# Two-layer diffusion trunk: gate product on GpSimd, uneven final stretches, weight loads ahead of pair sums, one sum moved

## The edit

It does five things. The product of the biased gate and u goes from VectorE (in `sgv_gate`) to GpSimd (`gated`, called from `rotated`): VectorE only adds the bias, into RSTD or STG, and GpSimd multiplies; VectorE waits for GpSimd's product of the tile before it writes there again, the rope no longer waits for VectorE's product, and TensorE waits for the last product before the output projection. The final stretches of 256 and 256 columns become 320 and 192. In the last stage VectorE adds the squares of block 6 before the residual of block 7, not after it. The four weight loads of the first gate and up pieces are issued ahead of the pair sum of the third tile that stood before each of them. In the second layer the sum over the third tile's squares (`stat_ffn(2, 20)`) comes behind one projection group.

```diff
--- before.py
+++ after.py
@@ -274,7 +274,7 @@
     dve_nb = count("dve_nb")
     dve_bn = count("dve_bn")
     dve_vn = count("dve_vn")
-    dve_sgu = count("dve_sgu")
+    pool_sgu = count("pool_sgu")
     dve_o = count("dve_o")
     dve_acc = count("dve_acc")
 
@@ -332,7 +332,7 @@
     WO = [(m, t) for t in range(NT) for m in range(8)]
     FO_LAST = [(m, t) for t in range(NT) for m in (6, 7)]
 
-    STRETCH = ((0, 512), (512, 768), (768, 1024), (1024, 1280), (1280, 1536))
+    STRETCH = ((0, 512), (512, 768), (768, 1024), (1024, 1344), (1344, 1536))
     stretch_tile = lambda s: STRETCH[s][0] // 512
     NF = ("nf",)
     NF_BANK = (6, 7, 5, 4, 6)
@@ -383,7 +383,8 @@
 
     def rstd(tag, t):
         if tag == NF and t > 0:
-            return STG[:, (t - 1) // 2, 512 + (t - 1) % 2 * 256:768 + (t - 1) % 2 * 256]
+            lo, hi = STRETCH[t]
+            return STG[:, lo // 512 - 1, 512 + lo % 512:512 + lo % 512 + hi - lo]
         return (RSTD[:], STG[:, 0, 512:1024], STG[:, 1, 512:1024])[t]
 
 
@@ -706,11 +707,11 @@
 
             for t in range(NT):
                 sgv_mm(l, t, (lambda: stat_ffn(1, 18)) if l == 1 and t == 0 else None)
-                if l == 1 and t == 0:
-                    stat_ffn(2, 20)
-                    state["sq"] += 21
                 for half in range(2):
                     group(("p1", l, 0, half, t), ("in", l, 0), half * 128, t)
+                    if l == 1 and t == 0 and half == 0:
+                        stat_ffn(2, 20)
+                        state["sq"] += 21
                 if l == 0 and t == 1:
                     for m in range(4):
                         stat(("n1", 0), m, 2)
@@ -786,6 +787,7 @@
                     turn(l, TURN_AT[g])
 
             mixed = lambda k, t: POOLED[:, k, tile(t)] if k < 2 else HY[:, k, tile(t)] if k < 6 else UT[:, k - 6, tile(t)]
+            e.wait_ge(*pool_sgu.at((l, 1, NT - 1)))
             for g, (m, t) in enumerate(WO):
                 pk = ("out", l, m // 2)
                 key = ("wo", l, m, t)
@@ -1290,7 +1292,6 @@
             cs = slice((t - 1) * 512, t * 512)
             if n >= 2:
                 e.wait_ge(*pool_qk.at(ROTATED[n - 2]))
-            e.wait_ge(*dve_sgu.now())
             e.wait_ge(*act_ln.at(("xb",) + rk))
             e.tensor_tensor(out=TMPF[:, 2 * b, :], in0=PS[:, bk, :], in1=ROPEC[:, cs], op=ALU.mult).then_inc(*psum.empty(key))
             e.wait_ge(*psum.full(("rope",) + rk))
@@ -1394,15 +1395,12 @@
             for j in range(2):
                 key = ("gate", l, t, j)
                 e.wait_ge(*psum.full(key))
-                if dve_sgu.n:
-                    e.wait_ge(*dve_sgu.now())
+                if t > 0:
+                    e.wait_ge(*pool_sgu.at((l, j, t - 1)))
                 biased = (RSTD[:], STG[:, 0, 512:1024])[j]
                 e.tensor_tensor(out=biased.rearrange("p (c n) -> p c n", c=4),
                                 in0=PS[:, psum.bank(key), :].rearrange("p (c n) -> p c n", c=4),
                                 in1=BSG[:, l * 2 + j, :].unsqueeze(1).to_broadcast([128, 4, 128]), op=ALU.add).then_inc(*psum.empty(key))
-                e.wait_ge(*psum.emptied(key))
-                e.wait_ge(*psum.emptied(("u", l, j, t)))
-                e.tensor_tensor(out=UT[:, j, tile(t)], in0=biased, in1=UT[:, j, tile(t)], op=ALU.mult).then_inc(*dve_sgu.up((l, j, t)))
 
         def ev_v(l, c):
             key = ("v", l, c)
@@ -1686,8 +1684,8 @@
             if s > 0:
                 resid_last(6, s)
                 scaled(s - 1, (0,))
+            add_squares(NF, 6, s, 15 + 2 * s)
             resid_last(7, s)
-            add_squares(NF, 6, s, 15 + 2 * s)
             if s > 0:
                 scaled(s - 1, (1,))
         scaled(4)
@@ -1709,8 +1707,19 @@
         def first_ada_piece(j):
             e.dma_start(out=ada_home(j), in_=w_ada[0, j]).then_inc(*ada_first[j - 4].up(j))
 
+        def gated(l, t):
+            for j in range(2):
+                biased = (RSTD[:], STG[:, 0, 512:1024])[j]
+                e.wait_ge(*psum.emptied(("gate", l, t, j)))
+                e.wait_ge(*psum.emptied(("u", l, j, t)))
+                e.tensor_tensor(out=UT[:, j, tile(t)], in0=biased, in1=UT[:, j, tile(t)], op=ALU.mult).then_inc(*pool_sgu.up((l, j, t)))
+
         def rotated(l, i):
+            if i == 3:
+                gated(l, 0)
             for half in range(2):
+                if half == 1 and i in (3, 1):
+                    gated(l, 1 if i == 3 else 2)
                 for t in (1, 2):
                     rk = (l, i, half, t)
                     b = rope_no[rk] % 2
@@ -1755,7 +1764,6 @@
                     for t in range(2):
                         for m in (1, 3, 5, 7):
                             pair_sum(key[1], m, t)
-                pair_sum(key[1], 2 * n + 1, 2)
             if key in (("in", 0, 3), ("in", 1, 7)):
                 l = key[1]
                 if l == 0:
@@ -1798,6 +1806,8 @@
                 e.wait_ge(*psum.full(piece_end[in_slot[i]]))
             e.dma_start(out=RING[:, i, 0:nk * PIECE], in_=src).then_inc(*ring_in[i].up(key))
             in_slot[i] = key
+            if key[0] in ("gate", "up") and key[2] < 2:
+                pair_sum(key[1], 4 * key[2] + 2 * (key[0] == "up") + 1, 2)
 
 
 
```

## The computation

```python
def layer(x, l, cond, rope, ctx_k, ctx_v):
    sh1, sc1, g1, sh2, sc2, g2 = ada_modulation(cond, w_ada[l], b_ada[l])
    h = rms_norm(x, norm1_g[l]) * (1.0 + sc1) + sh1
    p_pool, p_q, p_k, p_v, p_uv = jnp.split(h @ w_in[l], SPLITS, axis=-1)
    y_a = ...    # pooling over windows of 2, 4, 8, 16 and a small product
    if rope is not None:     # latent tokens only
        q1, q2, k1, k2 = (apply_axial_rope(t, *rope) for t in (q1, q2, k1, k2))
    y_b = ...    # differential attention, head norm
    y_c = chunk_spatial_gating(p_uv, sgu_norm_g[l], w_sgu[l], b_sgu[l])
    y = jnp.concatenate([y_a, y_b, y_c], axis=-1) @ w_out[l]
    x = x + g1 * y
    h2 = rms_norm(x, norm2_g[l]) * (1.0 + sc2) + sh2
    gate, up = jnp.split(h2 @ w_ffn_in[l], 2, axis=-1)
    x = x + g2 * ((jax.nn.silu(gate) * up) @ w_ffn_out[l])
    return x, k_cat, v

def chunk_spatial_gating(uv, g_n, w_s, b_s):
    B, L, _ = uv.shape
    u, v = jnp.split(jax.nn.gelu(uv), 2, axis=-1)
    v = layer_norm(v, g_n).reshape(B, L // CHUNK, CHUNK, SGU_GROUPS, SGU_GROUP_DIM)
    v = jnp.einsum('gpq,bnqgc->bnpgc', w_s, v) + b_s.T[None, None, :, :, None]
    return u * v.reshape(B, L, SGU_WIDTH)

y_prompt, y_sample = rms_norm(xp, final_g), rms_norm(xs, final_g)
```

## Where the time went without the edit

| | us |
|---|---|
| median of 3 runs | 1272.26 (1271.68 to 1467.6) |
| the profiled execution, its own time | 1271.4 |
| its span, slowest core | 1269.9 (all cores: 1267.2 to 1269.9) |
| TensorE busy | 1195.3 (94%) |
| VectorE busy | 565.6 (45%) |
| ScalarE busy | 539.3 (42%) |
| GpSimd busy | 192.4 (15%) |
| TensorE's granted clock, slowest core | 0.993 of full speed |

### Profiler output for the unedited kernel

One profiled execution on the slowest core, in us unless ns is written; L12 is line 12 of the kernel. 1 busy time (PEld: TensorE's weight loads), 2 busy tenths in 40 slices (PEclk: granted clock), 3 DMA queues, 4 the chain that ended last, 5 costly groups with the idle time before them and its releaser, 6 DMA issues.

```text
span 1269.9 us, 22414 instructions; the slowest of 8 cores (1267.2 to 1269.9 us)
## 1 busy us (share of the span) xinstructions
PE 1195.3 (94%) x7392; PEld 598.8 (47%) x7392; DVE 565.6 (45%) x1065; ACT 539.3 (42%) x761; POOL 192.4 (15%) x272
## 2 busy tenths in 40 slices
PE   2799989999999999999999999999999999999997
PEld 1354456654444444444445445665444444444445
DVE  0357968766311111212246796866631111112346
ACT  2485689957311111101147567995741111111114
POOL 2011532223010000000010153222300000000000
PEclk9999999999999999999999999999999999999998
DMA  9964254433173543133342424433315232323315
GB/s 179 199 148 84 51 84 87 81 55 58 24 121 64 100 67 67 34 52 55 60 62 55 86 53 77 92 73 63 53 26 89 35 66 41 60 46 50 60 30 199
DMA packets 34187, 94.75 MB, mean 75 GB/s; under 512 B 5536, under 2 KB 11296, under 8 KB 33312
## 3 DMA queue, kind: packets, MB, share of 16 engines
q0 software_dynamic: 24336, 75.41, 35.7%
q1 hardware_dynamic: 9744, 17.91, 4.3%
HBM read 158.22 MB, written 10.49 MB: 133 GB/s over the span
## 4 chain that ended last, share of the span: by engine, by line
PE 76%; ACT 8%; DVE 6%; DMA 5%; issue 4%; POOL 0%; DVEq 0%; ACTq 0%; POOLq 0%; SPq 0%
PE PS L844 29%; PE PS L872 10%; PE PS L803 6%; PE PS L827 6%; ACT ARENA L1058 5%; PE PS L669 5%; PE PS L555 4%; PE PS L882 4%; PE PS L653 2%; PE PS L916 2%; PE PS L571 2%; DMA RING<-w_ada 2%; DMA RING<-w_in 2%; DVE ARENA L1300 1%; PE PS L897 1%
## 5 line engine op out<-in xcount | busy, mean ns | idle before, releaser
L844 PE MATMUL PS<-HY,RING 128*128 128x512 bf16 x1728 | 374.6, 379 | 0.0
L844 PEld LDWEIGHTS PS<-HY,RING 128*128 128x128 bf16 x1728 | 168.8, 98 | 202.9 <-issue 0.8
L1505 DVE TENSOR_TENSOR ARENA<-PS,XB 128x512 bf16<-128x512 f32 x132 | 84.5, 686 | 327.9 <-PE PS L844 270.0
L1073 ACT ACTIVATE XB<-PS 128x512 bf16<-128x512 f32 x132 | 70.7, 596 | 353.1 <-PE PS L844 314.5
L1058 ACT ACTIVATE ARENA<-PS,NBA 128x1024 bf16<-128x1024 f32 x176 | 184.1, 1116 | 14.5 <-PE PS L654 12.9
L954 ACT ACTIVATE SQ<-X 128x512 bf16<-128x512 f32 (+1 forms) x118 | 70.3, 613 | 204.2 <-DVE X L1498 169.3
L1498 DVE SCALAR_TENSOR_TENSOR X<-PS,MOD,X 128x512 f32<-128x512 f32 x90 | 66.9, 748 | 154.7 <-PE PS L882 127.0
L555 PE MATMUL PS<-HY,RING 128*128 128x512 bf16 x528 | 121.8, 379 | 7.3 <-DVE TMPF L1295 4.6
L872 PE MATMUL PS<-ARENA,RING 128*128 128x512 bf16 x576 | 126.3, 379 | 0.7 <-issue 0.5
L669 PE MATMUL PS<-ARENA 128*128 128x129 bf16 x1408 | 108.7, 221 | 2.5 <-DVE TMPF L1436 1.2
L669 PEld LDWEIGHTS PS<-ARENA 128*128 128x128 bf16 x1408 | 80.9, 98 | 37.7 <-issue 35.7
(11 more groups left out here) (171 smaller groups left out, 1261.9 us busy)
## 6 DMA issues: line engine op xcount, KB each, us to landing
RING<-w_ffn_in POOLq DMA_DIRECT2D x44, 512.0 KB, 5.4
RING<-w_ada POOLq DMA_DIRECT2D x36, 512.0 KB, 7.3
RING<-w_in POOLq DMA_DIRECT2D x17, 512.0 KB, 6.6
RING<-w_ffn_out POOLq DMA_DIRECT2D x16, 512.0 KB, 5.4
X<-xin SPq DMA_DIRECT2D x6, 1024.0 KB, 10.2
RING<-w_out POOLq DMA_DIRECT2D x8, 512.0 KB, 7.9
yout<-X SPq DMA_DIRECT2D x8, 512.0 KB, 3.6
ARENA<-w_ada POOLq DMA_DIRECT2D x6, 512.0 KB, 25.5
```

The lines of the kernel that those rows point to most:

```text
L844: ins = e.matmul(PS[:, base + t, :], slot[:, k, jj * 128:jj * 128 + 128], HY[:, k, tile(t)], start=(k == 0), stop=(k == 7))
L1073: e.activation(out=XB[:, b, :], in_=PS[:, psum.bank(key), :], func=AF.Silu).then_inc(*psum.empty(key))
L1505: e.tensor_tensor(out=ACTB[:, j, tile(t)], in0=PS[:, psum.bank(key), :], in1=XB[:, len(ffn_done) % 3, :], op=ALU.mult).then_inc(*psum.empt ...
```

## A guess before measuring

TensorE, busy 94% of the span, was taken to bound the kernel, through its waits and the tail. 3.5 + 0.9 + 0.6 + 0.3 - 0.5 = 4.8 us, 4.3 kept: 1268.0 us, range 1265.0 to 1272.0.

## Timing with the edit

Faster: a run takes 0.5% less time than it did.

| | before | after |
|---|---|---|
| median | 1274.01 us (7 runs, lowest 1271.68) | 1266.77 us (7 runs, lowest 1265.58) |
| ratio to before | | 0.995, 95% interval 0.994 to 0.996 |
| spans of the cores in the profiled run | 1267.2 to 1269.9 us | 1258.1 to 1265.7 us |
| median core span | 1268.3 us | 1262.2 us |
| TensorE busy, slowest core | 1195.3 us | 1195.8 us |

The change makes the kernel 0.5% faster, some 6 us. Three of the executions (1380.08 and 1467.6 us before, 1396.51 us after) fell in a slower state of the chip; the medians above count them, the ratio compares the others (medians 1273.0 and 1266.7 us). The spans of the cores after scatter over 7.6 us, since the first stage, which waits for weights, ends at another time on each core. So what follows compares lengths of stages, from one matmul to another on the same core.

The account below looks back on a forecast made before the run.

Parts of the forecast that it names:

- The product: Projection groups' waits for a PSUM bank freed by the rope product: gate product to GpSimd returns about 3.5 of 4.6 us.
- GpSimd as a new brake: Between halves on GpSimd: the next rope product can wait for one of twelve added products; 0.5 us allowed as loss.
- the way to the slower side: GpSimd's stretched products hold back additions, rope products and TensorE wait, and the tail loses 1 us: about 1275 us.
- Some of it comes back as waits in the attention stage: Attention stage: some of the 4.8 us gain may return as waits, so only 4.3 us was kept.
- The moved sum: Second layer's last sum, waiting 1.1 us for ScalarE to free bank 5: a 3 us group ahead returns 0.9 us.
- The weight loads: Weight load issued before the additions: saves most of a 1.0 us wait, 0.6 us back.
- The tail: Behind the last matmul: shorter final products and addition off the chain, against a longer 320 column product; 0.3 us back.

## Afterwards

### Why the prediction was right in its total and wrong in some terms

The forecast was 1268.0 us, 4.3 us faster than 1272.26 us, in a range of 1265.0 to 1272.0 us; it measured 1266.77 us, and the gain was 0.5%, some 6.3 us. The main cause of the measured outcome is the one that it named: on VectorE, the product of the biased gate and u, with its waits for its own inputs, ran ahead of the rope product that empties a PSUM bank, and TensorE waited for that bank. With the product on GpSimd alone, and all else as before, the kernel took 1266.94 us (0.9956 of before); with the product put back and all else changed it took 1271.82 us (0.9993). That the sum came within some 2 us is in part luck: two of its terms were too small, two gave nothing or a loss, and the two taken off for side effects were guesses, one of which (GpSimd) did not come at all.

- **The product, expected to give 3.5 us back: right in mechanism, undersized.** The prediction took 3.5 of 4.6 us of the listed waits for the rope product and allowed 0.5 us for GpSimd. The stretches from gating to scores fell from 56.1 to 52.4 us and from 53.6 to 50.9 us, 6.4 us. TensorE's wait for the rope product fell by 4.3 us, not by 3.5 (from 4.6 to 0.3 us; less on the three cores whose clock had fallen there, where it had been 2.9 to 3.3 us); its 1.2 us of waits for the maxima that bound the scores, which VectorE takes behind the same products, went too and had not been counted. The saving on VectorE for the first pair was 3.8 - 1.2 = 2.6 us, from the first bias addition to the rope product, where the prediction had said 2 us per pair: waits between dependent instructions left with the product.
- **GpSimd as a new brake, 0.5 us and the way to the slower side: wrong, it cost nothing.** Its twelve products took 1.14 to 1.16 us each, and no engine waited for one. A GpSimd addition beside VectorE's long shifted additions still took 2.7 us (2.8 us before), and the stretches from gating to scores got shorter all the same.
- **Some of it comes back as waits in the attention stage, 0.5 us: so in the second layer, but near nothing over both layers at full clock; the size was not worked out.** On cores whose clock held, the stretch from the first to the last score matmul of the second layer went from 99.6 to 99.9 us, and that of the first layer from 98.6 to 98.3 us. In the second layer two waits for VectorE's results, some 15 us in, grew; core 1 before and core 1 after:

```profile
PE PS L669 <- DVE TMPF L1436: 0.6, 1, 0.6
...
PE PS L639 <- DVE SQ L1362: 0.2, 1, 0.2
```

```profile
PE PS L670 <- DVE TMPF L1434: 0.9, 1, 0.9
PE PS L640 <- DVE SQ L1363: 0.6, 1, 0.6
```

  The medians of that stretch, 99.65 us before and 100.65 us after, differ by more because of the clock. Right behind the later of these waits the granted clock fell, to between 0.5 and 0.6 of full clock as read in slices of 2 us, for some 4 us, on 3 of 8 cores before and on 5 of 8 after, and those cores took 0.7 us longer than the others of their kernel. With the product on GpSimd that happened on 20 of 24 cores (three kernels), with it on VectorE on 7 of 24 (three kernels, one with the product one place later, where the stretch took 99.1 us at full clock). Whether the longer waits are what makes more cores fall isn't shown, nor why VectorE's results come later. ScalarE paces that stage: 88 exponentials of 1.11 us each make 98 us of it.
- **The moved sum, 0.9 us back: wrong, it gave nothing.** Its wait of 1.1 us did go, but the stretch from the layer's first projection matmul to its first gating matmul stayed at 56.4 us (56.35 before). A new wait of 1.2 us stands some 8 us later, where the groups that project to v need a bank that ScalarE empties only behind the norm it had to compute anyway (L983). ScalarE sets the pace there, and TensorE's earlier arrival only moved the wait. With the product on GpSimd alone and the sum left in its place, the stretch took 56.4 us as well. The step that failed is the one that took a wait covered by a group for time won.
- **The weight loads, 0.6 us back: right, undersized.** The first groups of the FFN took 41.9 instead of 42.8 us in the first layer and 41.9 instead of 42.35 us in the second, 1.35 us in all. The wait of 1.0 us that the prediction went by was that of one layer on one core; the other cores had such waits of 0.5 to 1.4 us in all, core 0 in both layers.
- **The tail, 0.3 us back: wrong, it lost 0.25 us** (39.95 to 40.20 us from its first matmul to the end). The final products did fall, from 2.36 to 1.83 us, and the last residual did start 0.8 us behind its matmul. But the prediction counted the addition of squares as part of the chain. It ran beside the square on ScalarE, which ended later, so that taking it away saved nothing (1.20 us before and 1.19 us without it, from the last residual to the last sum), while putting it ahead of the residual made that and its square late in an earlier stretch too, a wait of 0.6 us between matmuls. With stretches of 256 and 256 columns and the new order the stage took 40.25 us: the sizes of the stretches themselves made 0.05 us.

Whether the gain needs GpSimd was tried as well. With the product on VectorE one place later, behind each of the next two rope products, the kernel took 1267.59 us (ratio 0.9962, 0.9946 to 0.9978, which overlaps the 0.994 to 0.996 of the change); in the stretches themselves it kept 2.5 of 3.7 us (on cores at full clock) and 1.8 of 2.7 us. The place in the order, with the waits that go with it, is the larger part, VectorE's load the smaller.

### What to carry to other kernels

When one engine empties the banks of another, what counts first is not how busy it is (here about a third of the effect) but what stands ahead of the emptying instruction in its order (the other two thirds); work whose result is needed much later goes behind it, and on another engine if one has room. A wait that is gone is not yet time won: look for the engine that paces the stage, and measure the stage from end to end, not the wait. And before taking an instruction off a chain, check that none beside it ends later: here the addition ended before the square that the last sum needed as well. Compare the length of a stage on cores with the same clock: a median over cores can move by 0.7 us because more of them had a stretch of lower clock.

### What the runs showed of the hardware that had not been expected

**The same product took 0.69 or 1.24 us on VectorE, and it was GpSimd that decided.** In the kernel before, four of the twelve products began while GpSimd was in the midst of an addition and took 1.23 or 1.24 us; the other eight took 0.69 us. Two additions beside such a product took 2.50 us together, 1.25 us each as ever. In the kernel with the product deferred, VectorE's product began first: it took 0.68 us all twelve times, and a GpSimd addition that started inside it took 1.58 us. Core 2 (start, us, instruction):

```profile
116.25 0.68 DVE L1409 TENSOR_TENSOR ARENA<-RSTD,ARENA 128x512 bf16<-128x512 f32 x1
116.48 1.58 POOL L1727 TENSOR_TENSOR ARENA<-TMPF 128x512 bf16<-128x512 f32 x1 [11.78 <-DVE TMPF L1298]
```

The one that starts second is held up by the one that runs. VectorE's product, begun 0.68 us before GpSimd's addition ended, took 0.55 us longer; GpSimd's addition, begun 0.45 us before the product ended, took 0.32 us longer. The Trainium skill's page "SBUF — State Buffer", section "SBUF: two separate sides", says of the port pair that the two share that the first to start holds it for its whole instruction, and the other blocks; on VectorE's side this holds for an operation with two SBUF inputs, against one of GpSimd that reads SBUF. These traces agree on who is held up; in both cases the delay was 0.13 us less than what the first still had to run.

**A slack hid the clock, and the change uncovered it.** Behind the 2.0 us wait for the first bias addition, which every core has, the granted clock fell on some cores and not on others. It has two levels, 1.2 and 2.4 GHz; core 3 of the kernel before had a mean of 0.57 of full clock from 116 to 120 us, and core 0 had full clock; yet all cores took 56.0 or 56.1 us from the first gating matmul to the first score matmul. The slower matmuls filled waits: in that stretch TensorE's waits for the rope product came to 2.6 or 2.7 us on the five cores whose clock held, and to 1.0 or 1.1 us on the three where it fell. In the changed kernel, where that wait is 0.3 us in all, the cores that fell took longer. Core 0, which fell, and core 1, which did not (stretch; its us, busy us and instructions of PE, PEld, DVE, ACT and POOL; clock, DMA share, GB/s):

```profile
120.00:124.00 4.00, 4.00 (x30) 2.06 (x29) 2.60 (x5) 1.72 (x3) 3.12 (x4) 0.61 0.01 2
...
120.00:124.00 4.00, 4.00 (x36) 2.03 (x35) 2.55 (x4) 2.69 (x5) 4.00 (x4) 1.00 0.18 68
```

They took 54.0 and 52.3 us. So 1.7 us of the gain is lost on such cores, cores 0 and 5 in that run, and the slowest core of that run was core 0, which also fell in the second layer's attention stage. Why one core's clock falls behind that wait and another's doesn't stays open.
